# A decoder layer on one core: row projections, sample values and gate products re-ordered around the chunk chain, new keys of the sample attention as block-diagonal products

### What does this kernel compute?

```python
# branch A, one step per chunk of a head; s is the head's 128x128 state
v_new = u_i - w_i @ s
o_i   = qg_i @ s + attn_i @ v_new
s     = s * gl_i + kd_i.T @ v_new
o = rmsnorm(o, norm_w) * silu(z)
# branch B: sink attention over a window of 128 keys; for the samples 128 cached keys and 4 new ones
k_all = concatenate([k_prev, sk]); v_all = concatenate([v_prev, sv])
p = exp(s - m); p = p / (sum(p) + exp(sink - m)); o_b = p @ v_all
x = x + (sigmoid(gate_a) * o + sigmoid(gate_b) * o_b) @ w_out
x = x + hier_moe(rmsnorm(x))
```

### What does the change do?

In every head the last two row matmuls of the last 128 rows go from ahead of the chain to behind its first new values; the sample values go into step 1 of the chain; the next head's first projection goes from steps 1 to 3 and the end to steps 2 and 3 and the end. ScalarE does the gates of the last rows behind the first new values instead of ahead of them. VectorE does six of the eight gate products ahead of the copy of the sample's state products and two in step 1; GpSimd decays the sample states ahead of the last rows' gates. Behind the heads the key transposes wait for the chain's rows and not for the mixed rows, the turns of the mixed rows are spread through the sample attention, and the probabilities of the four new keys are laid out as 32x32 blocks with zeros outside, so that two matmuls with all 32 new value rows replace 32 with 4 rows each. The loads of the new values for single sequences fall away.

```diff
@@ TensorE, head
-                scores(3)
                 rows(3, 0, 2)
+                scores(3)
@@
-                pe.wait_ge(s_smp_done, h * 13 + 13)
-                pe.sem_inc(s_passed, 1)
-                mm(b6[0:TS, 64:192], sS[:, 5, 96:128], sS[:, 0, :], start=True, stop=False)
...
-                rows(3, 6, KC)
+
+                def sample_values():
+                    pe.wait_ge(s_smp_done, h * 13 + 13)
+                    pe.sem_inc(s_passed, 1)
+                    mm(b6[0:TS, 64:192], sS[:, 5, 96:128], sS[:, 0, :], start=True, stop=False)
...
                 each(3, Rk, Tt).then_inc(s_wT_ps, 1)
@@ chain
                     last = mm(PB[0][:, o], Tt[:, n, :], Rv[:, n, :], start=True, stop=n == 0)
-                    if n:
+                    if n == 0:
+                        last.then_inc(s_vn_ps, 1)
+                        rows(3, 6, KC)
+                        pe.wait_ge(s_wT_done, h + 1)
+                    else:
                         mm(PB[0][:, o], nwT[:, n, :], St, start=False, stop=True).then_inc(s_vn_ps, 1)
                         pe.wait_ge(s_o_done, 1 + h * NT + n)
                         mm(PB[1][:, o], qT[:, n, :], St, start=True, stop=True)
-                        if follows:
-                            if n == 1:
+                        if n == 1:
+                            sample_values()
+                        elif follows:
+                            if n == 2:
                                 pe.wait_ge(s_wch_in, h * 64 + 128)
-                            first_group(2 * n - 2, 2 * n - 1)
-                    else:
-                        last.then_inc(s_vn_ps, 1)
-                        pe.wait_ge(s_wT_done, h + 1)
+                            first_group(4 * n - 8, 4 * n - 6)
...
-                    if n and follows:
-                        first_group(2 * n - 1, 2 * n)
+                    if n >= 2 and follows:
+                        first_group(4 * n - 6, min(4 * n - 4, 7))
...
-                    first_group(6, KC)
+                    first_group(7, KC)
@@ ScalarE, head
-                gate_tanh(4)
-                act_functions(LN_EXP_SET)
                 act.wait_ge(s_wT_ps, h + 1)
...
                     act.activation(vnew[:, n, :], PB[0][:, n * P:(n + 1) * P], ACT.Copy).then_inc(s_vn_done, 1)
+                    if n == 0:
+                        gate_tanh(4)
+                    if n == 2:
+                        act_functions(LN_EXP_SET)
@@ VectorE, head
+                for n in range(NP - 1):
+                    gated(n)
                 dve.wait_ge(s_smp_ps, h * 11 + 8)
                 cp(wqo[:, :, :].rearrange("p a (b l) -> p a b l", b=B), b6[:, 0:64].rearrange("p (b a l) -> p a b l", b=B, a=2)).then_inc(s_smp_done, 1)
-                gate_mul(4)
...
-                for n in range(NP):
-                    for u in range(2):
-                        last = stt(gates[:, n, 1, u * HD:(u + 1) * HD], PB[4][:, n * P + u * HD:n * P + (u + 1) * HD],
...
                         stt(St, St, hsc[:, 5, n:n + 1], PB[3][:, o], ALU.mult, ALU.add).then_inc(s_S_done, 1)
+                        if n == 1:
+                            dve.wait_ge(s_gate_done, 1 + h * NT + NT)
+                            gated(NP - 1)
                     dve.wait_ge(s_o_ps, h * NP + (n + 1))
                     if n == 0:
                         cp(orow[:, n, :], PB[2][:, o]).then_inc(s_o_done, 1)
+                        gate_mul(4)
@@ TensorE, behind the heads
-            pe.wait_ge(s_mix_done, 1 + H * NT)
-            pe.wait_ge(s_sS_done, 1 + H)
+            pe.wait_ge(s_o_done, 1 + H * NT)
             pe.wait_ge(s_keys_in, 64)
...
+            pe.wait_ge(s_mix_done, 1 + H * NT)
+            turn_mixed(0)
+            turn_mixed(1)
             pe.wait_ge(s_att_dve, 3)
...
-                last = tr(PB[1][0:L, g * P:(g + 1) * P], pS[:, g, P:], ident[:, :])
+                last = tr(PB[1][0:TS, g * P:(g + 1) * P], pS4[:, g, :, :].rearrange("p b l -> p (b l)"), ident[:, :])
             last.then_inc(s_att_ps, 1)
-            pe.wait_ge(s_cache_in, 16 * (1 + B))
+            turn_mixed(2)
+            turn_mixed(3)
...
+            for v in range(2):
+                mm(PB[2][0:HD, :].rearrange("p (a j v t) -> p v a j t", a=2, j=4, v=2)[:, v, :, :, :], kvrow[0:TS, NP, ds(v * HD + 2 * HD, HD)],
+                   pT4[0:TS, v:4:2, :].rearrange("p a (j t) -> p a j t", j=4), start=v == 0, stop=False)
             for g in range(4):
                 for j in range(4):
                     b, v = (g // 2) * 4 + j, g % 2
-                    o = PB[2][0:HD, (2 * b + v) * 32:(2 * b + v + 1) * 32]
-                    mm(o, vrows[:, b, v * HD:(v + 1) * HD], pTs[:, g, 32 * j:32 * j + 32], start=True, stop=False)
-                    last = mm(o, v4[0:L, b, v * HD:(v + 1) * HD], pT4[0:L, g, 32 * j:32 * j + 32], start=False, stop=True)
+                    last = mm(PB[2][0:HD, (2 * b + v) * 32:(2 * b + v + 1) * 32], vrows[:, b, v * HD:(v + 1) * HD], pTs[:, g, 32 * j:32 * j + 32],
+                              start=False, stop=g == 3 and j == 3)
...
+            pe.wait_ge(s_att_dve, 4)
+            turn_mixed(NP)
@@ VectorE, behind the heads
             step(tt(pS, pS, aS[:, :, 6:7].to_broadcast([P, 4, P + L]), ALU.mult))
+            for a in range(2):
+                ch.inc(tt(pS4[:, 2 * a:2 * a + 2, 4 * a:4 * a + 4, :], pS[:, 2 * a:2 * a + 2, P:P + L].unsqueeze(2).to_broadcast([P, 2, 4, L]),
+                          quarter[:, :].unsqueeze(1).unsqueeze(3).to_broadcast([P, 2, 4, L]), ALU.mult))
```

More of the change, by code:

```diff
@@ L105, in program @@
         bsel = sb("bsel", [TS, B])
+        quarter = sb("quarter", [P, 4])
         s_le = sb("s_le", [TS, TS])
@@ L202, in program @@
         vrows = cut(B, 2 * HD)
-        v4 = cut(B, 2 * HD)
         kS = cut(2 * B, P + L)
@@ L209, in program @@
         aS = cut(4, 8)
+        pS4 = cut(4, B, L)
         attn_end = top[0]
@@ L472, in program @@
         row_bank = (PB[5], PB[6], PB[5], PB[5])
+        turn_bank = (0, 2, 4, 6, 0)
         def act_functions(which):
@@ L551, in _ @@
             sp.wait_ge(s_sS_done, 1 + H)
-            for b in range(B):
-                sp.dma_start(v4[0:L, b, :], kvrow[b * L:(b + 1) * L, NP, 2 * HD:]).then_inc(s_cache_in, 16)
             def load_gate_up(a, k, e):
@@ L637, in _ @@
             pool.sem_inc(s_xt_ps, 3)
-            for t in (ones[:, :], m_le[:, :], m_gt[:, :], m_ge[:, :], blk[:, :, :], bsel[:, :]):
+            for t in (ones[:, :], m_le[:, :], m_gt[:, :], m_ge[:, :], blk[:, :, :], bsel[:, :], quarter[:, :]):
                 ch.inc(pool.memset(t, 1.0))
@@ L659, in _ @@
             ch.inc(keep(blk[:, :, :], 0, [[-L, B], [0, L]], 1))
+            ch.inc(keep(quarter[:, :], 0, [[-32, 4]], 1))
             step(keep(bsel[:, :], 0, [[-L, B]], 1))
+            ch.inc(keep(quarter[:, :], 31, [[32, 4]], -1))
             ch.inc(keep(identh[:, :], -HB, [[-1, HB]], 1, ALU.not_equal, 1.0))
@@ L699, in _ @@
                     R = rows_of[n]
+                    if i == NP:
+                        pool.wait_ge(s_smp_ps, h * 11 + 8)
+                        pool.tensor_tensor(Sb[:, :, :], Sb[:, :, :], hgl.unsqueeze(2).to_broadcast([P, B, P]), ALU.mult).then_inc(s_decay_done, 1)
                     pool.wait_ge(s_rows_done, 1 + h * NT + (i + 1))
@@ L708, in _ @@
                         pool.dma_start(s_conv[:, :, ds(h * P, P)], crow[3:27, :, :]).then_inc(s_conv_out, 16)
-                pool.wait_ge(s_smp_ps, h * 11 + 8)
-                pool.tensor_tensor(Sb[:, :, :], Sb[:, :, :], hgl.unsqueeze(2).to_broadcast([P, B, P]), ALU.mult).then_inc(s_decay_done, 1)
                 pool.wait_ge(s_sW_done, h * 3 + 3)
@@ L968, in _, with mixed_turned @@
             act.sem_inc(s_att_act, 1)
+            def mixed_turned(n):
+                R = rows_of[n]
+                act.wait_ge(s_hT_ps, 2 * NT + (2 * n + 1))
+                cpa(hT[:, 0:4, n * P:n * P + R], PB[turn_bank[n]][:, :].rearrange("p (c k) -> p c k", c=4)[:, :, 0:R]).then_inc(s_mT_act, 1)
+            mixed_turned(0)
+            mixed_turned(1)
             act.wait_ge(s_att_ps, 6)
             cpa(pTs, PB[0][:, :].rearrange("p (a k) -> p a k", a=4)).then_inc(s_att_act, 1)
-            cpa(pT4[0:L, :, :], PB[1][0:L, :].rearrange("p (a k) -> p a k", a=4)).then_inc(s_att_act, 1)
+            cpa(pT4[0:TS, :, :], PB[1][0:TS, :].rearrange("p (a k) -> p a k", a=4)).then_inc(s_att_act, 1)
+            mixed_turned(2)
+            mixed_turned(3)
             act.wait_ge(s_att_ps, 7)
@@ L977, in _ @@
                         PB[2][0:HD, :].rearrange("p (b v u k l) -> p v u b k l", b=B, v=2, u=2, k=4)[:, v, u, :, :, :]).then_inc(s_att_act, 1)
[L979 to L982, removed]
+            mixed_turned(NP)
             def stats(n):
@@ L1397, in head @@
                 turn_p(1)
+                rows(3, 0, 2)
                 scores(3)
-                rows(3, 0, 2)
                 grow(5)
@@ L1416, in head @@
```

(70 more changed lines are left out.)

### What did one profiled run look like?

One profiled execution on the slowest core, in us unless ns is written; L12 is line 12 of the kernel. 1 busy time (PEld: TensorE's weight loads), 2 busy tenths in 40 slices (PEclk: granted clock), 3 DMA queues, 4 the chain that ended last, 5 costly groups with the idle time before them and its releaser, 6 DMA issues.

```text
span 1507.3 us, 22562 instructions
## 1 busy us (share of the span) xinstructions
PE 1309.1 (87%) x7688; PEld 715.7 (47%) x7688; DVE 620.4 (41%) x1667; ACT 365.6 (24%) x938; POOL 237.1 (16%) x362
## 2 busy tenths in 40 slices
PE   6999999999999999999997897687877797797881
PEld 5566575665656647556475655232322232232220
DVE  3453644536545365354653125542232232222225
ACT  2243422334323243233333111011111111111112
POOL 3401112111121111211211000141111111111100
PEclk9999999999999999999998698699998898999995
DMA  9321202211122112221113501699999999999985
GB/s 255 49 59 45 71 14 71 58 42 51 37 71 58 42 30 57 71 57 38 40 39 128 193 30 67 251 387 419 410 418 397 418 397 380 420 402 407 403 327 193
DMA packets 125254, 275.13 MB, mean 183 GB/s; under 512 B 21660, under 2 KB 93526, under 8 KB 100502
## 3 DMA queue, kind: packets, MB, share of 16 engines
q1 hardware_dynamic: 104150, 196.21, 36.6%
q10 hardware_dynamic: 8912, 63.31, 10.2%
q0 software_dynamic: 12160, 15.19, 3.2%
HBM read 272.43 MB, written 27.87 MB: 199 GB/s over the span
## 4 chain that ended last, share of the span: by engine, by line
PE 68%; DMA 20%; DVE 7%; issue 2%; ACT 1%; POOL 1%; ACTq 0%; DVEq 0%; POOLq 0%; SPq 0%
DMA arena<-in_w_up 19%; PE PB L1199 12%; PE PB L1167 11%; PE PB L1619 11%; PE PB L1141 4%; PE PB L1524 4%; PE PB L1243 3%; PE PB L1307 2%; PE PB L1335 2%; PE PB L1639 1%; PE PB L1162 1%; PE PB L1121 1%; PE PB L1455 1%; PE PB L1206 1%; PE PB L1415 1%
## 5 line engine op out<-in xcount | busy, mean ns | idle before, releaser
L1619 PE MATMUL PB<-arena 128*64 128x512 f32 x1024 | 264.1, 664 | 81.2 <-DMA arena<-in_w_up 72.6
L1619 PEld LDWEIGHTS PB<-arena 128*64 128x64 f32 x1024 | 76.4, 152 | 241.5 <-issue 148.2
L1199 PE MATMUL PB<-arena 128*128 128x384 f32 x512 | 190.2, 512 | 0.0
L1167 PE MATMUL PB<-arena 128*128 128x512 f32 x384 | 172.1, 598 | 0.0
L959 ACT ACTIVATE arena<-PB 128x512 f32<-128x512 f32 (+3 forms) x116 | 60.0, 521 | 403.9 <-PE PB L1627 212.9
L2174 DVE TENSOR_SCALAR arena<-arena 128x256 f32<-128x256 f32 x32 | 9.4, 295 | 329.7 <-ACT arena L1020 329.6
L1639 PE MATMUL PB<-arena 128*64 128x512 f32 x512 | 118.2, 604 | 10.6 <-issue 6.9
L1199 PEld LDWEIGHTS PB<-arena 128*128 128x128 f32 x512 | 97.4, 198 | 58.4 <-issue 11.7
L1167 PEld LDWEIGHTS PB<-arena 128*128 128x128 f32 x384 | 70.4, 190 | 80.4 <-issue 79.8
L701 POOL TENSOR_TENSOR arena<-arena 128x128 f32<-128x128 f32 (+1 forms) x40 | 18.1, 454 | 462.0 <-DVE arena L1786 462.0
L1639 PEld LDWEIGHTS PB<-arena 128*64 128x64 f32 x512 | 35.1, 138 | 70.5 <-issue 63.3
(11 more groups left out here) (452 smaller groups left out, 2007.9 us busy)
## 6 DMA issues: line engine op xcount, KB each, us to landing
arena<-in_w_gate SPq DMA_DIRECT2D x64, 1024.0 KB, 10.4
arena<-in_w_down SPq DMA_DIRECT2D x64, 1024.0 KB, 17.3
arena<-in_w_up ACTq DMA_DIRECT2D x60, 1024.0 KB, 14.7
arena<-in_w_in SPq DMA_DIRECT2D x58, 512.0 KB, 5.6
Sb<-in_state_dn SPq DMA_DIRECT2D x8, 512.0 KB, 4.1
out<-Sb POOLq DMA_DIRECT2D x8, 512.0 KB, 3.9
arena<-in_w_out SPq DMA_DIRECT2D x1, 4096.0 KB, 13.4
arena<-in_w_up SPq DMA_DIRECT2D x4, 1024.0 KB, 8.5
```

Of the source, the lines that this page charges most:

```text
L1167: done = mm(PB[g][:, :], wch[:, c, g, :], hT[:, c, 0:TP], start=c == 0, stop=c == KC - 1)
L1199: last = mm(row_bank[n][0:R, 0:3 * P], hT[:, c, n * P:n * P + R], wrow[:, c, :, :].rearrange("p g k -> p (g k)"), start=c == 0, stop=c == ...
L1619: last = mm(gu_bank[a][half[k], :], xT[:, a, c, half[k]], wgu[a][:, k, :, c, :], start=c == 0, stop=c == KC - 1)
```

### How long did it take before?

| what | value |
|---|---|
| median of three runs | 1523.11 us (1516.17 to 1616.9) |
| the profiled execution, its own time | 1508.95 us |
| its span | 1507.3 us |
| TensorE busy | 1309.1 us (87%) |
| VectorE, ScalarE, GpSimd busy | 620.4, 365.6, 237.1 us |
| chain that ended last: TensorE, DMA, VectorE | 68%, 20%, 7% of the span |

### What happened to the run time?

New time over old: 0.9746, so faster.

The changed kernel takes 1474.22 us, median of four runs (1470.12 to 1477.07), against 1519.64 us for the kernel before on the same chip. The ratio is 0.9746 with a 95% interval of 0.9709 to 0.9783, so it is 2.2% to 2.9% faster. The median of before contains one disturbed run of 1616.9 us, which the ratio leaves out. The two profiled executions have spans of 1507.3 and 1472.5 us, 34.8 us apart.

The account below looks back on a forecast made before the run. TensorE was taken to bound the heads, all engines in turn the sample attention. 22 us from eight heads and 9 us behind them make 31 us from some 1518 us: 1488 us, range 1472 to 1509.

Parts of the forecast that it names:

- The waits in the heads: Inside the eight heads: TensorE's few named waits can be won, about 2.8 us a head, 22 us over eight.
- 1.6 for the first new values: Per head, two row matmuls put into TensorE's 1.7 us wait for the first new values win 1.6 us.
- 0.4 for the second chunk: Per head, moving gate products shortens TensorE's 0.7 us wait before the second chunk by 0.4 us.
- 0.6 for the scores: Per head, row matmuls filling TensorE's 0.9 us wait before the scores win 0.6 us.
- 0.5 for the sample values: Per head, sample values that no longer wait for their copy win 0.5 us more.
- 0.3 for a first step with less filling: Per head, the first chunk step of the chain has less to fill it and loses 0.3 us.
- Key transposes ahead of the mixed rows: In the sample attention, 16 key transposes no longer wait 4.6 us for the mixed rows; 3.5 us won.
- Half of the value products: In the sample attention, two block products replace the four-row products with the values, half of them all; about 5 us saved.
- Turns of the mixed rows inside the attention: Two of five mixed-row turns go into the 5.3 us softmax gap, two more cover the evictions; together 4 us won.
- the sample turn alone behind it: Behind the sample attention, the sample turn now stands alone behind VectorE's gating; 3 us lost.
- The expert stage keeps its length: Behind the sample attention, the expert stage starts earlier by the 9 us left there and keeps its length.
- The slower outcome that was held possible: Gate products in the chain hold state updates 1 us at 24 steps, lone sample turn costs 6 us more; 1526 us.

### Why was the prediction right in its sum and wrong in some of its steps?

**The outcome and its cause.** The main cause is waiting time of TensorE taken out of the eight heads. With the heads' changes alone the kernel took 1482.97 us against 1510.18, a ratio of 0.9818; with the changes behind the heads alone it took 1504.43 us, a ratio of 0.9965. The forecast was 1488 us, a gain of 31 us from about 1518; measured were 1474.22 us. By the ratio of the full change (0.9746, interval 0.9709 to 0.9783) the gain is 33 to 44 us of 1518, and the profiled span is 34.8 us shorter. Of these 34.8 about 20 are waits in the heads and 7 are clock in the heads, by the price of a half-clock stretch below, and 7.4 come from behind the heads. The forecast was near in its sum, but the clock was no part of it.

**The waits in the heads: right.** The forecast was 2.8 us a head: 1.6 for the first new values, 0.4 for the second chunk, 0.6 for the scores, 0.5 for the sample values, less 0.3 for a first step with less filling. At full clock a head went from about 94.0 to 91.67 us, 2.4 us; the 94.0 come from the one full-clock head of the kernel before with useless matmuls set into its waits (94.31 us, less 0.3 for the matmuls). Putting the last rows, their tanh and the table load back ahead of the chain cost 1.85 us a head (93.52 us in heads at full clock), the largest part. Putting the sample values back cost 0.6 us (92.28). The 0.9 us ahead of the scores is gone: from the turn of probabilities ahead of it (116.25 us before, 116.41 after) to the first head's state products (129.26 and 128.26) it takes 11.85 us instead of 13.01, so 1.2 us were won; a new wait of 0.4 us at the start of the next head takes some of it back. The new waits behind step 1 of the chain are 0.2 and 0.3 us, where 0.3 in all had been counted. The parts, undone one at a time, need not add up to the whole.

**The clock in the heads: the step that was missed.** The forecast of 22 us for the heads held all matmuls at their old speed. The heads gave 27.3 us. In each of the eight heads of the kernel before there was a half-clock stretch (granted clock 0.83 over 10 us; the last two row matmuls took 2.66 us in the seventh head); in the changed kernel five of eight heads have none (1.00, 1.46 us). A head with one costs about 1.6 us more than one without, in the same kernel (93.31 against 91.67 us). By that price the kernel before paid about 13 us, and the changed kernel about 6: twice 1.6 and some 3 in the last head. That leaves about 7 us for the clock and about 20 for the waits, close to the 22 that had been counted. In the trace of before, four instructions of the same row matmuls take 1.46 us in one place and 2.66 us in another; that was the sign to follow. With the sample values put back ahead of the chain the half clock returned in seven of eight heads, and the span grew by 17.8 us, of which the waits explain 5. Why the half clock falls where it does stays open: with only the last rows put back, it stood in five of eight heads.

The Trainium skill, in "TensorE: Matmul & The Clock Gate", section "What's actually happening", says that the array runs at either of two clocks, that the slow one is the default and that activity releases the fast one. The trace agrees on the two levels: the same two row matmuls take 2.66 us where the clock fell (0.50 for part of them) and 1.46 us where it did not. More matmuls did not bring the fast clock back here: with useless ones in both waits of the kernel before, seven of eight heads still fell, and the kernel took 1513.96 us against 1509.68.

**Behind the heads: the sum near by luck, its terms off.** Forecast were 9 us (the four terms make 9.5); 10.6 were won ahead of the output projection and 3.2 given back behind it, 7.4 in all. The sum came near because a term too high, a term too low and a loss that was not counted cancelled.
- Key transposes ahead of the mixed rows, forecast 3.5 us: it was 1.5, from 12.66 to 11.21 us between the last chain step and the scores. The scores also need the copy of the new keys, and VectorE makes it only when the last head's stores have landed. The wait went from one engine's release to another's and stayed.
- Half of the value products, forecast 5 us: it was 8.2, from 12.1 to 3.9. The forecast kept the remaining 16 products at their old pace, a product every 0.35 us in alternation with the four-row ones at half clock (0.50). After the change 16 products, 32 instructions in the profile, take 2.05 us in one row at the full clock. The clock's factor of two alone leaves 0.17 us of the 0.35; one takes 0.12 now. The rest goes with the alternation, which was not tested by itself.
- Turns of the mixed rows inside the attention and the sample turn alone behind it, forecast +4 and −3 us: inside they cost 1.2 us twice, and at the end 8.6 us became 5.3, so 1.0 us net. The first 1.2 us: the scores ran at half clock (granted 0.50 from 797 to 799 us), 1.99 us where they took 1.11, and VectorE lays out the blocks in 0.3 us. The second: two turns took 2.96 us, most of it at half clock, where TensorE had waited 1.25 us.
- "The expert stage keeps its length" holds (550.7 and 550.8 us), but the output projection and the routing ahead of it do not: 100.4 us became 103.6. The output projection's matmuls now start at half clock. The windows below give the stretch, its length, the busy time of PE, PEld, DVE, ACT and POOL, the granted clock, the DMA share and GB/s. The first three are of the kernel before, where the long row of turns ran directly ahead.

```profile
846.60:852.30 5.70, 4.85 (x32) 4.65 (x32) 2.85 (x4) 1.52 (x6) 2.70 (x4) 0.50 0.33 55
852.30:856.00 3.70, 3.41 (x28) 2.99 (x26) 2.64 (x5) 1.90 (x4) 0.03 (x1) 1.00 1.02 420
856.00:860.00 4.00, 3.91 (x9) 1.82 (x10) 0.04 (x1) 0.00 (x0) 0.00 (x0) 1.00 1.20 283
```

The changed kernel, around the start of its projection:

```profile
812.90:818.20 5.30, 2.15 (x24) 1.84 (x24) 2.85 (x4) 0.28 (x1) 2.73 (x4) 0.71 0.56 176
818.20:822.00 3.80, 3.80 (x5) 1.73 (x6) 0.00 (x0) 0.00 (x0) 0.00 (x0) 0.51 1.08 357
```

Before, the clock had risen ahead of the projection's first matmul. After, TensorE is busy 2.15 us of the 5.3 ahead of it, and the first 3.8 us of the projection run at half clock. It takes 62.9 us instead of 61.1 from first matmul to last. Another 1.3 us lie behind the routing's last product, where TensorE is idle for 9.26 us and not 7.95 until the first turn of the experts, which waits for gathered rows. In two other kernels with the same changes behind the heads (the sample values or the last rows put back) this idle time was 7.87 and 7.96 us, and in the one with the changes behind the heads alone 9.61, so the trace does not put it down to the change.

**The slower outcome that was held possible** had VectorE's gate products inside the chain hold the state updates by 1 us at each of 24 steps. They do not: the waits for the state are 0.16 to 0.22 us. Its other half was a lone sample turn 6 us dearer; the turn waits 2.73 us, and the stretch it ends got 3.4 us shorter. The 1526 us given for it was also wrong as a sum: 24 and 6 us on top of 1488 make 1518.

### What carries over to other kernels?

When one engine is nearly always busy, list its few named waits, ask of each which work that is already in its stream could stand there, and move just that; here two row matmuls, a tanh and a table load were worth 1.85 us a head. Look also at the granted clock of each stretch and at groups whose single instructions come in two speeds, before and after: a new order of the same matmuls can win or lose as much by the clock as by waits. When a wait is taken from one operand, read which operand comes next, as the landed store did behind the key transposes.

### What did the runs show that was not expected?

- Matmuls set into the waits made things worse: three of them a head, about 0.3 us more than the wait they fill, cost 12.5 us in all (1522.19 against 1509.68 us), while the half-clock stretch got longer (granted clock over 10 us mostly 0.66 where it was 0.83).
- The same instructions do not always meet the same clock. In the run with the changed heads alone, four of seven periods are 91.4 to 91.7 us and the others up to 94.9, with the same instructions in each of these heads. With the last rows put back ahead of the chain, four runs of one kernel took 1485.37 to 1498.13 us, at mean granted clocks of 0.939 to 0.926.
- In the kernel before the clock rose to 1.00 at 852.3 us, while TensorE had run nothing but transposes since 847.45 us. The Trainium skill, in "TensorE: Matmul & The Clock Gate", section "Part 4: PE-mode transpose", says that transposes do not count as activity in the way that other matmuls do. This trace does not bear that out, as far as one rise can tell; from 835.4 to 846.6 us small products kept TensorE busy for 11.20 of 11.20 us, and the granted clock stayed at 0.50.
